# Two-block attention model on one core: linear-attention chunks over more selection rounds, sparse pairs' projections moved into pair attention, pooling chain regrouped

## Chip, cores and metric

The kernel runs on one core of one Trainium2 chip. The metric is the device time of one execution in microseconds, given as the median of several runs.

## What is computed

The input is one sequence of 1024 tokens of width 1024, in float32. The first block has three mixers side by side on one projection of the normalised input: gated linear attention (GLA), sparse attention (DSA) and a pooling mixer. Their gated outputs are joined, projected and added to the input. Cut to what the change touches, the reference is:

```
# linear attention, chunks of 64 tokens, 4 heads
A = where(tril, qe @ ke.T, 0)                # within a chunk
S = decay * S + kd.T @ v                     # state from chunk to chunk
o_gla = A @ v + qe @ S
y_gla = rmsnorm(o_gla) * silu(gate)

# sparse attention, 6 heads of 64, query blocks of 128
score = sum_h relu(q_idx @ k_idx.T) * w_idx  # indexer, 4 heads of 32
idx = top_k(score where visible, 256)
y_dsa = softmax((q . k[idx]) / 8 + bias) @ v[idx] * silu(gate)

# pooling, windows 2, 4, 8, 16 on 64 channels each
y_pool = ((c - c shifted by w) / count - u) @ pool_w * scale * silu(gate)
```

The second block is a forgetting-attention layer and a dilated-attention layer, each with a gated side input, and a last norm. The change touches neither.

## The kernel before, in words

Each engine has a program of its own, written out by hand in one block per engine, and the engines meet at semaphores. What an engine does beside its main work is set by tables at the top of the file.

**Projections.** A weight tile of 128 columns is projected as two **half passes** of 512 tokens. Operands are split into a high and a low part, so one half pass is 8 contraction blocks of three matmuls, 24 matmuls of 128x512 (L907 to L909). A half pass may be cut into two **pieces** of 12 matmuls. POOL (GpSimd) splits each weight tile in the order of the passes (L780, L782) into one of two slots, and TensorE can't begin a tile before its split. In the first block, tiles 16 to 19 are q, k, v and gate of DSA's first head pair, 20 to 23 those of the second, 24 to 27 those of the third. The list `PAIR_HALVES` orders ten units of a pair: q0, q1, k0, k1, v0, v1 (half passes), X0 (four transposes of v, L947), g0, X1, g1.

**Selection.** VectorE picks the 256 best keys for query blocks 2 to 7, one block after another; blocks 5 to 7 go through `threshold()`. It counts how many scores lie above a candidate (L2319), adjusts the candidate with two small instructions (L2340, L2341) and repeats. Round 0 is the first count, 1 to 8 are the coarse rounds, 9 to 31 the fine ones; a tail with a scan over the row (L2347 to L2350) ends the block. After every round `beside(i, r)` may run other VectorE work: a chunk of linear attention (`GLA_ROUNDS`; L2229 masks, L2235 updates the state), a gated GLA output (`TURNED_AT`; L2249) or one of `pieces` (such as `pool_outputs`, L2258).

**Linear attention on TensorE.** `gla_step(n)`, n = 0 to 15, handles two chunks of one head pair. The state that VectorE writes for a chunk is waited for by the next step (L1085). Half passes of the first pairs are put between the parts of a step.

**After linear attention, on TensorE.** Four half passes of pair 0, `turn_output(0)` and `(1)` (transposes of the GLA output, L1143), then for n = 2 to 5 one unit of pair 0 and `turn_output(n)`. `turn_output(n)` waits until VectorE has done n - 1 gated outputs, since it writes over a bank that `gated_outputs(n - 2)` reads. Then come the last units of pair 0, units of pairs 1 and 2 with `pool_products(0)` and `(1)` (L1153) among them, `bias_tables` (L1048), and pair attention.

**Pooling on POOL.** `first_windows` waits for all six turns (`pool.wait_ge(GL["ot"], 6)`). Then come `pooled(0)`, two more window steps and `pooled(1)`; the table `between` names ahead of which weight tile's split each stands. `pooled(b)` scales two halves of 64 partitions (L843) and subtracts the input (L845). Its result feeds `pool_products(b)`, that feeds `pool_outputs(b)` on VectorE, and `bias_tables` waits for all four of those outputs.

**Pair attention.** For each DSA head pair TensorE writes the scores of two query blocks (L1221) with projection units behind each, and then loops over eight query blocks: scores, transposes (L1235), values (L1250), spread (L1258), with projection pieces of a later pair between them (`pair_units`). The first scores of a pair's second head bank wait for VectorE (L2418), which comes there only when all blocks are selected.

Of the kernel before, what the change touches and what calls it, by code (L numbers as in the profile page):

```python
# [12 lines left out]
ALU = mybir.AluOpType  # L13
# [153 lines left out]
def slot_passes():  # L167
# [17 lines left out]
    def gated():  # L185
# [20 lines left out]

IDX_STEPS = {4: (6, 0), 5: (6, 1), 6: (6, 2), 7: (6, 3),
             12: (7, 0), 13: (7, 1), 14: (7, 2), 15: (7, 3)}
GLA_ROUNDS = {4: range(12, 32, 2), 5: range(0, 32, 2), 6: range(0, 12, 2)}
TURNED_AT = {(6, 24): 0, (6, 25): 1, (6, 27): 2, (6, 29): 3, (6, 30): 4, (7, 1): 5}  # L210
LATE_SCALES = ((5, 2), (5, 3))
RESIDUAL_TURNS = ((0,), (1,), (2,), (3,), (4,), (5,), (6, 7), ())

# [4 lines left out]
def pair_units(kind, p, t):  # L218

    def unit(n, part=None):  # L220
        return (n // 2, n % 2, part)
    if kind == "fox":
        n = t if t < 6 else t + 2
        return ([unit(7)] if t == 6 else []), unit(n, 0), unit(n, 1), ([unit(6)] if t == 5 else [])
    n = (4 if p == 0 else 8) + t // 4
    turned = [unit(6 + t // 3)] if p == 1 and t in (0, 3) else []
    return turned, (unit(n, t // 2 % 2) if t % 2 else None), None, []


def units_done(units):  # L230
# [79 lines left out]
def build(nc, a):  # L310
    ctx = ExitStack()
    with ctx:
# [453 lines left out]
        def _(pool):  # L766
# [51 lines left out]
            def gates(which):  # L818

                for n in which:  # L820
                    z = gg[:, n] if n < 3 else pg[:, n - 3]
                    pool.wait_ge(GL["gate"], n + 1)
                    pool.tensor_tensor(z, z, gb_x[:, n % 2], ALU.mult).then_inc(GL["mmul"], 1)
# [9 lines left out]
            def pooled(b, dst, other, done, n):  # L833

                pool.wait_ge(windows, done)
                pool.wait_ge(w_split, n)
                for u, src in enumerate((dst, other)):
                    rows = slice(64 * u, 64 * u + 64)
                    pool.tensor_tensor(src[rows, 0:16], src[rows, 0:16], pfix[rows, b, 0:16], ALU.mult).then_inc(windows, 1)
                pool.wait_ge(windows, done + 2)  # L840
                for u, src in enumerate((dst, other)):
                    rows = slice(64 * u, 64 * u + 64)
                    pool.tensor_scalar(dst[rows, :], src[rows, :], pfix[rows, b, 16:17], None, ALU.mult).then_inc(windows, 1)  # L843
                pool.wait_ge(windows, done + 4)
                pool.tensor_tensor(dst, dst, pu[:, b], ALU.subtract).then_inc(GL["pool"], 1)  # L845

# [20 lines left out]
            def heads(i, h0):  # L867
                for h in (h0, h0 + 1):
# [2 lines left out]
            between = {3: (lambda: heads(3, 0), lambda: heads(3, 2)), 5: (bias_negative,), 6: (lambda: heads(4, 0),),  # L871
                       7: (lambda: heads(4, 2), to_chunk_end), 9: (lambda: heads(5, 0), decayed_keys), 10: (lambda: heads(5, 2),),
                       14: (lambda: heads(6, 0), lambda: heads(6, 2)), 17: (lambda: heads(7, 0), lambda: heads(7, 2)),
                       19: (lambda: gates((0, 1, 2)),), 20: (lambda: gates((3, 4)),), 21: (first_windows,),
                       22: (lambda: pooled(0, win_a, win_b, 4, 22),), 23: (second_windows,),
                       24: (third_windows, lambda: pooled(1, win_c, win_b, 16, 24))}

            last = slot_passes()
            pool.wait_ge(ones_in, 16)
# [24 lines left out]
        def _(pe):  # L904
# [287 lines left out]
            def pair_attention(kind, base, first):  # L1192
# [16 lines left out]
                def one(p, turn_, follow):  # L1209
# [61 lines left out]
                        pe.wait_ge(pass_free[half], p * NB + (first + NB))  # L1271
                    scores(0, 0)
                    if kind == "dsa" and p == 0:
                        project(2, [(b, half, None) for b, half in PAIR_HALVES[2:3]])
                    if follow and kind == "fox":
                        project(next_pair(kind, p), [pair_units(kind, p, 0)[1]])
                    elif kind == "fox":
                        spread(NT - 1, p - 1)
                    scores(1, 0)
                    if kind == "dsa" and p == 0:  # L1280
                        project(2, [(b, half, None) for b, half in PAIR_HALVES[3:4]])
                    if p > 0 and (follow or kind == "dsa"):
                        spread(NT - 1, p - 1)
                    for i in range(NT):
# [33 lines left out]
                if kind == "dsa":  # L1318
                    project(0, halves[0:4])
                    turn_output(0)  # L1320
                    turn_output(1)
                    for n in range(2, 6):
                        project(0, halves[n + 2:n + 3])
                        turn_output(n)
                    project(0, halves[8:])
                    project(1, halves[0:4])
                    pool_products(0)
                    project(1, halves[4:])
                    project(2, halves[0:2])
                    pool_products(1)  # L1330
                    bias_tables()
                    pe.wait_ge(IX["relu"], IDX_H * (NT - 2))
                else:
                    project(0, halves[2:])
                    pe.wait_ge(FC["cum"], 1)
                    later(pe, NF, "back", 2 * KB)
# [251 lines left out]
        def _(act):  # L1588
# [220 lines left out]
            def attention(kind, base, rows):  # L1809
# [48 lines left out]
                def pair(p, turn_, follow):  # L1858
# [25 lines left out]

                    exp(0)
                    if kind == "dsa" and p == 0:
                        projected(2, 2, [(b, half, None) for b, half in PAIR_HALVES[2:4]])
                    if p > 0:
                        store(p - 1)
                    for half in range(2):  # L1890
# [73 lines left out]
                if kind == "dsa":  # L1964
                    inverse_roots()
                    projected(0, 0, halves[0:1])
                    normed(0, 4)
                    projected(0, 0, halves[1:2])
                    normed(4, 8)
                    gates((0, 1))  # L1970
                    projected(0, 0, halves[2:4])
                    gates((2, 3))
                    projected(0, 0, halves[4:6])
                    gates((4,))
                    projected(0, 0, halves[6:])
                    projected(1, 1, halves[0:4])
                    store_gla()
                    projected(1, 1, halves[4:5])
                    load_bias()
                    projected(1, 1, halves[5:])  # L1980
                    act.wait_ge(GL["mmul"], 5)
                    projected(2, 2, halves[0:2])
                    for b in range(2):
                        store_pool(b)
                    bias_tables()
                else:
                    if kind == "fox":
                        projected(0, 0, halves[2:4])
                        decay(0, 0)
                    projected(0, 0, halves[4:])  # L1990
# [151 lines left out]
        def _(dve):  # L2142
# [120 lines left out]
            def beside(i, r):  # L2263

                nonlocal chunk
                pieces = {(2, 14): lambda: indexer_weights(obanks[0], 4, NT, 3), (3, 7): log_gates, (3, 10): gate_sums, (3, 18): decayed_queries,
                          (4, 8): chunk_keys, (6, 13): inverse_roots, (7, 13): lambda: pool_outputs(0), (7, 26): lambda: pool_outputs(1)}
                if (i, r) in pieces:
                    pieces[i, r]()
                if r in GLA_ROUNDS.get(i, ()):  # L2270
# [34 lines left out]
            def threshold(i, w, z):  # L2305
# [36 lines left out]
                    beside(i, 9 + k)  # L2342
                small(dve.tensor_scalar(z, z, cand, side, ALU.subtract, ALU.mult))
                count(0.0, over, ALU.is_gt)
                small(dve.tensor_scalar(over, over, float(TOPK), None, ALU.subtract))
                small(dve.tensor_scalar(flag, z, 0.0, None, ALU.is_equal))
                small(dve.tensor_tensor_scan(flag, ones[:, 0:1].broadcast_to([P, w]), flag, over, ALU.mult, ALU.add))  # L2347
                small(dve.scalar_tensor_tensor(flag, z, 0.0, flag, ALU.is_equal, ALU.mult))
                small(dve.tensor_tensor(flag, z, flag, ALU.is_lt))
                dve.tensor_scalar(flag, flag, NEG, None, ALU.mult).then_inc(IX["sel"], 1)  # L2350
# [477 lines left out]
```

## Time and profile before

| | |
|---|---|
| median of 3 runs | 2902.96 us (2902.62 to 2904.70) |
| the profiled execution, its own time | 2900.97 us |
| its span in the trace | 2899.2 us |
| TensorE busy | 2788.4 us (96% of the span), 16908 matmuls |
| VectorE busy | 1167.8 us (40%) |
| ScalarE busy | 903.2 us (31%) |
| POOL busy | 1025.4 us (35%) |
| mean granted TensorE clock | 0.98 of full speed |

TensorE is busy for nearly the whole span, but the average hides that the stages differ: in the first 470 us VectorE is the engine with the fullest schedule. All times below are microseconds from the start of the span.

### The profile page before, as it was taken

What the parts mean: (1) busy time and instruction counts of PE and PEld (TensorE: products, weight loads), DVE (VectorE), ACT (ScalarE), POOL (GpSimd) and SP (SyncE); (2) the same over time, 40 slices, a digit from 0 to 9 for tenths busy, and PEclk for the clock granted to TensorE, in tenths of its full rate; (3) what the DMA queues carried; (4) which work ended last, traced back from release to release, by engine and by line L of the source; (5) the groups of instructions that cost most, each with busy time, mean ns of one, the idle gap of its engine ahead of it and who ended that gap; (6) DMA issues with size and microseconds to landing.
All of it is one profiled execution on the core that took longest, in us unless ns stands there. A gap on an engine that the chain in (4) does not pass through costs nothing.

```text
span 2899.2 us, 41295 instructions
## 1 busy us (share of the span) xinstructions
PE 2788.4 (96%) x16908; PEld 2168.4 (75%) x16908; DVE 1167.8 (40%) x2954; ACT 903.2 (31%) x1701; POOL 1025.4 (35%) x447
## 2 busy tenths in 40 slices
PE   7999898899999999998999999999999999999998
PEld 5766675677777777776887878888888888887787
DVE  7987897556433334335345011111112121114423
ACT  5322413552333433434123222222222222214112
POOL 2532491133322222223542433333333323333542
PEclk9999899999999999999999999999999999999999
DMA  4110021121211111112221111111111111114211
GB/s 116 37 30 23 22 72 56 66 74 38 67 38 38 51 52 52 52 44 88 66 72 56 54 44 37 44 45 44 37 48 48 37 45 44 44 37 146 66 51 66
DMA packets 221335, 155.57 MB, mean 54 GB/s; under 512 B 25254, under 2 KB 207948, under 8 KB 221020
## 3 DMA queue, kind: packets, MB, share of 16 engines
q1 hardware_dynamic: 210076, 122.55, 14.6%
q10 hardware_dynamic: 11072, 30.39, 3.0%
q8 instruction: 134, 2.20, 0.3%
q14 instruction: 53, 0.43, 0.0%
HBM read 133.45 MB, written 19.47 MB: 53 GB/s over the span
## 4 chain that ended last, share of the span: by engine, by line
PE 50%; DVE 1%; issue 1%; ACT 1%; DMA 0%; ACTq 0%; DVEq 0%
PE proj L907 14%; PE proj L909 14%; PE proj L908 14%; PE out L1426 2%; PE score L1374 1%; PE score L1404 1%; PE score L1383 1%; PE proj L947 1%; PE out L908 0%; PE out L907 0%; PE out L909 0%; PE out L1393 0%; DMA y_scratch<-arena 0%; DVE arena L2406 0%; DVE arena L2533 0%
## 5 line engine op out<-in xcount | busy, mean ns | idle before, releaser
L907 PE MATMUL proj<-act_hi,w_hi 128*128 128x512 f32 x2560 | 1032.2, 403 | 10.5 <-ACT hT L1849 4.4
L909 PE MATMUL proj<-act_hi,w_lo 128*128 128x512 f32 x2560 | 1004.4, 392 | 0.0
L908 PE MATMUL proj<-act_lo,w_hi 128*128 128x512 f32 x2560 | 1003.8, 392 | 0.0
L780 POOL TENSOR_TENSOR w_hi<-w_raw,ones 128x1024 fp32r<-128x1024 f32 x175 | 420.8, 2404 | 1587.6 <-PE proj L909 1585.9
L907 PEld LDWEIGHTS proj<-act_hi,w_hi 128*128 128x128 f32 x2560 | 485.3, 190 | 123.6 <-issue 17.8
L909 PEld LDWEIGHTS proj<-act_hi,w_lo 128*128 128x128 f32 x2560 | 484.6, 189 | 104.7
L908 PEld LDWEIGHTS proj<-act_lo,w_hi 128*128 128x128 f32 x2560 | 485.9, 190 | 95.6 <-issue 0.2
L782 POOL TENSOR_TENSOR w_lo<-w_raw,w_hi 128x1024 fp32r<-128x1024 f32 x175 | 433.3, 2476 | 13.7
L1849 ACT ACTIVATE arena<-proj 128x512 f32<-128x512 f32 x236 | 175.9, 754 | 662.7 <-PE proj L909 638.7
L2533 DVE SCALAR_TENSOR_TENSOR arena<-arena,score 128x256 f32<-128x256 f32 (+1 forms) x192 | 76.1, 427 | 718.1 <-PE score L1374 677.3
L1875 ACT ACTIVATE arena<-score 128x512 f32<-128x512 f32 (+3 forms) x264 | 115.7, 487 | 194.2 <-PE score L1235 194.1
L2406 DVE CUSTOM_DVE_ANT_0 arena<-arena,score 128x512 f32<-128x512 f32 (+3 forms) x160 | 80.9, 543 | 215.4 <-PE score L1221 215.4
L1865 ACT ACTIVATE arena<-arena 128x256 f32<-128x256 f32 (+7 forms) x176 | 135.2, 770 | 93.7 <-DVE arena L2427 55.3
L1235 PEld LDWEIGHTS score<-ident,arena 128*128 128x128 f32 x792 | 87.0, 142 | 80.9 <-issue 39.4
L1849 ACT ACTIVATE hT<-proj 128x512 f32<-128x512 f32 x78 | 66.3, 851 | 246.3 <-PE proj L909 238.2
L1235 PE MATMUL score<-ident,arena 128*128 128x128 f32 x792 | 119.9, 285 | 10.1 <-ACT arena L1865 9.4
L2319 DVE TENSOR_SCALAR_CACHE_REDUCE arena<-arena 128x768 bf16<-128x768 f32 (+2 forms) x99 | 113.0, 1141 | 3.2
L1221 PE MATMUL score<-arena 64*128 64x512 f32 (+3 forms) x432 | 100.2, 541 | 5.6 <-DVE arena L2427 2.2
L907 PE MATMUL proj<-res_parts,w_hi 128*128 128x512 f32 x256 | 99.8, 390 | 0.0
L909 PE MATMUL proj<-res_parts,w_lo 128*128 128x512 f32 x256 | 99.6, 389 | 0.0
L908 PE MATMUL proj<-res_parts,w_hi 128*128 128x512 f32 x256 | 99.6, 389 | 0.0
L1250 PE MATMUL out<-arena 128*64 128x128 f32 x1296 | 87.9, 281 | 9.6 <-ACT arena L1875 9.6
(292 smaller groups left out, 2994.0 us busy)
## 6 DMA issues: line engine op xcount, KB each, us to landing
w_raw<-dil_w_in_dram SPq DMA_DIRECT2D x80, 512.0 KB, 3.7
w_raw<-fox_w_in_dram SPq DMA_DIRECT2D x32, 512.0 KB, 4.1
w_raw<-w_in_dram SPq DMA_DIRECT2D x23, 512.0 KB, 3.8
y_scratch<-arena ACTq DMA_DIRECT2D x21, 512.0 KB, 3.7
act_lo<-y_scratch SPq DMA_DIRECT2D x21, 512.0 KB, 6.2
arena<-decay_scratch ACTq DMA_DIRECT2D x16, 512.0 KB, 5.7
w_raw<-ple_w_gate_dram SPq DMA_DIRECT2D x16, 512.0 KB, 3.7
arena<-x_dram SPq DMA_DIRECT2D x12, 512.0 KB, 4.7
```

Source lines behind the costliest of these rows:

```text
L780: pool.tensor_tensor(hi, raw, one.unsqueeze(1).broadcast_to([P, KB, P]), ALU.mult).then_inc(w_hi_done, 1)
L782: pool.tensor_tensor(lo, raw, hi.bitcast(F32), ALU.subtract).then_inc(w_split, 1)
L907: pe.matmul(bank, hi, a_hi, start=first, stop=False)
L908: pe.matmul(bank, hi, a_lo, start=False, stop=False)
L909: return pe.matmul(bank, lo, a_hi, start=False, stop=last)
L1221: mm = pe.matmul(score[:, 0, hh * 512:hh * 512 + w], Q["q"][0][rows, i * P:(i + 1) * P], Q["k"][0][rows, lo:lo + w], start=True, stop=True)
L1235: mm = pe.transpose(score[:, 1, hh * 512 + b * P:hh * 512 + (b + 1) * P], R["p"][hh][i % 2][:, (b0 + b) * P:(b0 + b + 1) * P], ident[:, :])
L1250: mm = pe.matmul(obanks[i % 2][cols, 0:P], Q["v"][0][:, b0 + b, cols], R["pT"][hh][:, q % 2, b * P:(b + 1) * P], start=(b0 + b == 0), stop ...
L1849: act.activation(dst, src, ACT.Copy, scale=scale if role == "q" else 1.0).then_inc(pass_free[half], 1)
L1865: act.activation(R["p"][hh][i % 2][:, 0:width], R["p"][hh][i % 2][:, 0:width], ACT.Exp, bias=R["st"][:, s:s + 1], scale=-1.0, accum_out=R[ ...
L1875: act.activation(R["pT"][hh][:, q % 2, 0:nb * P], score[:, 1, hh * 512:hh * 512 + nb * P], ACT.Copy).then_inc(S["te"], 1)
L2319: small(dve.tensor_scalar(flag, z, least, None, op, ALU.add, accum_out=into))
```

## The change

Four things are edited; the lines of the changed kernel lie one or a few below those of before.

1. `GLA_ROUNDS`: block 5 takes 14 chunks (16 before), about two in five rounds instead of one in two; block 6 takes 8 (6 before), between rounds 1 and 21. Rounds 32 and 33 are two new places in the tail. `inverse_roots` moves from (6, 13) to (6, 24).
2. `TURNED_AT`: gated output 0 moves from (6, 24) to (6, 33), the tail of block 6, and outputs 1 to 5 to rounds 0, 7, 11, 12 and 15 of block 7 (before, only the last was in block 7). The two `pool_outputs` move from rounds 13 and 26 of block 7 to 25 and 32.
3. Projections: of 18 half passes behind linear attention and ahead of the loop of pair 0, 14 stay. Pair 1's X and gate units take the two places beside the first scores, where pair 2's k was. Pair 2's q and k go into the loop of pair 0, one piece on each of eight steps (before: a piece on each odd step). Pair 2's v and gate go into the loop of pair 1 in the same way. So each of these two loops gets four pieces more. ScalarE's evacuations follow.
4. POOL: `pooled(0)` stands ahead of tile 21's split, and the two later window steps and `pooled(1)` all ahead of tile 22's (before they were spread ahead of 22, 23 and 24). The scaling instruction gets a second operation, a multiplication by 1.0.

```diff
-GLA_ROUNDS = {4: range(12, 32, 2), 5: range(0, 32, 2), 6: range(0, 12, 2)}
-TURNED_AT = {(6, 24): 0, (6, 25): 1, (6, 27): 2, (6, 29): 3, (6, 30): 4, (7, 1): 5}
+GLA_ROUNDS = {4: range(12, 32, 2), 5: (0, 3, 5, 8, 10, 13, 15, 18, 20, 23, 25, 28, 30, 33), 6: (1, 4, 7, 9, 12, 15, 18, 21)}
+TURNED_AT = {(6, 33): 0, (7, 0): 1, (7, 7): 2, (7, 11): 3, (7, 12): 4, (7, 15): 5}
...
-    n = (4 if p == 0 else 8) + t // 4
-    turned = [unit(6 + t // 3)] if p == 1 and t in (0, 3) else []
-    return turned, (unit(n, t // 2 % 2) if t % 2 else None), None, []
+    if p == 0:
+        return [], unit(t // 2, t % 2), None, []
+    turned = [unit(4 + t // 2)] if t in (4, 6) else []
+    return turned, unit(4 + t // 2 if t < 4 else 6 + t // 2, t % 2), None, []
...
-                    pool.tensor_scalar(dst[rows, :], src[rows, :], pfix[rows, b, 16:17], None, ALU.mult).then_inc(windows, 1)
+                    pool.tensor_scalar(dst[rows, :], src[rows, :], pfix[rows, b, 16:17], 1.0, ALU.mult, ALU.mult).then_inc(windows, 1)
...
-                       19: (lambda: gates((0, 1, 2)),), 20: (lambda: gates((3, 4)),), 21: (first_windows,),
-                       22: (lambda: pooled(0, win_a, win_b, 4, 22),), 23: (second_windows,),
-                       24: (third_windows, lambda: pooled(1, win_c, win_b, 16, 24))}
+                       19: (lambda: gates((0, 1, 2)),), 20: (lambda: gates((3, 4)),),
+                       21: (first_windows, lambda: pooled(0, win_a, win_b, 4, 21)),
+                       22: (second_windows, third_windows, lambda: pooled(1, win_c, win_b, 16, 22))}
...
                     scores(0, 0)
                     if kind == "dsa" and p == 0:
-                        project(2, [(b, half, None) for b, half in PAIR_HALVES[2:3]])
+                        project(1, [(b, half, None) for b, half in PAIR_HALVES[6:8]])
...
                     scores(1, 0)
                     if kind == "dsa" and p == 0:
-                        project(2, [(b, half, None) for b, half in PAIR_HALVES[3:4]])
+                        project(1, [(b, half, None) for b, half in PAIR_HALVES[8:]])
...
                     project(0, halves[8:])
-                    project(1, halves[0:4])
+                    project(1, halves[0:2])
                     pool_products(0)
-                    project(1, halves[4:])
-                    project(2, halves[0:2])
+                    project(1, halves[2:5])
                     pool_products(1)
+                    project(1, halves[5:6])
                     bias_tables()
...
-                          (4, 8): chunk_keys, (6, 13): inverse_roots, (7, 13): lambda: pool_outputs(0), (7, 26): lambda: pool_outputs(1)}
+                          (4, 8): chunk_keys, (6, 24): inverse_roots, (7, 25): lambda: pool_outputs(0), (7, 32): lambda: pool_outputs(1)}
...
                 count(0.0, over, ALU.is_gt)
+                beside(i, 32)
...
                 small(dve.tensor_tensor_scan(flag, ones[:, 0:1].broadcast_to([P, w]), flag, over, ALU.mult, ALU.add))
+                beside(i, 33)
```

On POOL, behind `pooled(0)`, the order before was this (L843 and L845 are `pooled(0)`, L780 and L782 the split of tile 22, L828 and L829 the second window step, and the last two rows the split of tile 23):

```order
L843 TENSOR_SCALAR arena<-arena 64x1024
L845 TENSOR_TENSOR arena<-arena 128x1024 [waits pool_windows]
L780 TENSOR_TENSOR w_hi<-w_raw,ones 128x1024 [waits w_loaded0,pass_done1]
L782 TENSOR_TENSOR w_lo<-w_raw,w_hi 128x1024 [waits w_hi_done]
L828 COPY arena<-arena 128x1 [waits pool_windows]
L829 TENSOR_TENSOR arena<-arena 128x1023
L828 COPY arena<-arena 128x2 [waits pool_windows]
L829 TENSOR_TENSOR arena<-arena 128x1022
L780 TENSOR_TENSOR w_hi<-w_raw,ones 128x1024 [waits w_loaded1,pass_done1]
L782 TENSOR_TENSOR w_lo<-w_raw,w_hi 128x1024 [waits w_hi_done]
```

Now the split of tile 22 (the last two rows) stands behind the third window step and `pooled(1)`:

```order
L829 COPY arena<-arena 128x4 [waits pool_windows]
L830 TENSOR_TENSOR arena<-arena 128x1020
L829 COPY arena<-arena 64x8 [waits pool_windows]
L830 TENSOR_TENSOR arena<-arena 64x1016
L840 TENSOR_TENSOR arena<-arena 64x16 [waits w_split,pool_windows]
L840 TENSOR_TENSOR arena<-arena 64x16
L844 TENSOR_SCALAR arena<-arena 64x1024 [waits pool_windows]
L844 TENSOR_SCALAR arena<-arena 64x1024
L846 TENSOR_TENSOR arena<-arena 128x1024 [waits pool_windows]
L781 TENSOR_TENSOR w_hi<-w_raw,ones 128x1024 [waits w_loaded0,pass_done1]
L783 TENSOR_TENSOR w_lo<-w_raw,w_hi 128x1024 [waits w_hi_done]
```

So tile 22 passed from the third split ahead of the pooling's end to the place behind all of it. On VectorE the fourth gated output, for which the last turn waits, stood in the fine rounds of block 6 (128x896 is a count of block 6; L2249 is a gated output):

```order
L2249 SCALAR_TENSOR_TENSOR arena<-out,arena 128x512 [waits gla_mmul,gla_ot,idx_top]
L2319 TENSOR_SCALAR arena<-arena 128x896
L2340 TENSOR_SCALAR arena<-arena 128x1 [waits idx_top]
L2341 TENSOR_SCALAR arena<-arena 128x1 [waits idx_top]
L2249 SCALAR_TENSOR_TENSOR arena<-out,arena 128x512 [waits gla_mmul,gla_ot,idx_top]
```

Now it and the fifth stand in the fine rounds of block 7 (128x1024 is a count of block 7):

```order
L2342 TENSOR_SCALAR arena<-arena 128x1 [waits idx_top]
L2250 SCALAR_TENSOR_TENSOR arena<-out,arena 128x512 [waits gla_mmul,gla_ot,idx_top]
L2320 TENSOR_SCALAR arena<-arena 128x1024
L2341 TENSOR_SCALAR arena<-arena 128x1 [waits idx_top]
L2342 TENSOR_SCALAR arena<-arena 128x1 [waits idx_top]
L2250 SCALAR_TENSOR_TENSOR arena<-out,arena 128x512 [waits gla_mmul,gla_ot,idx_top]
```

The fourth gated output is thus behind the whole tail of block 6 and eleven rounds of block 7.

## Rows read from the trace of the kernel before

**Rows 1.** VectorE's waits in block 5: what waited, for what, us, times, longest.
```profile
DVE arena L2235 <- PE out L1088: 8.3, 9, 2.6
DVE hT L2229 <- PE score L1074: 7.4, 5, 2.4
DVE hT L2229 <- issue: 2.2, 1, 2.2
```

**Rows 2.** VectorE's waits from 302.2 to 334, the chunks of block 6.
```profile
DVE arena L2235 <- PE out L1088: 3.3, 3, 2.3
DVE hT L2229 <- PE score L1074: 3.0, 2, 2.2
```

**Rows 3.** VectorE's timeline: start, us, engine, line, operation, out<-in, shapes.
```profile
256.83 0.66 DVE L2235 SCALAR_TENSOR_TENSOR arena<-arena,hT,out 48x96 f32<-48x96 f32 x2
257.52 1.01 DVE L2319 TENSOR_SCALAR_CACHE_REDUCE arena<-arena 128x768 bf16<-128x768 f32 x1
...
259.14 1.01 DVE L2319 TENSOR_SCALAR_CACHE_REDUCE arena<-arena 128x768 bf16<-128x768 f32 x1
...
302.30 1.09 DVE L2319 TENSOR_SCALAR_CACHE_REDUCE arena<-arena 128x896 bf16<-128x896 f32 x1
...
362.20 0.75 DVE L2249 SCALAR_TENSOR_TENSOR arena<-out,arena 128x512 f32<-128x512 f32 x1
...
385.12 3.16 DVE L2348 SCALAR_TENSOR_TENSOR arena<-arena 128x896 bf16<-128x896 f32 x1
...
391.96 1.22 DVE L2319 TENSOR_SCALAR_CACHE_REDUCE arena<-arena 128x1024 bf16<-128x1024 f32 x1
...
412.18 1.28 DVE L2319 TENSOR_SCALAR_CACHE_REDUCE arena<-arena 128x1024 bf16<-128x1024 f32 x1
...
414.07 1.28 DVE L2319 TENSOR_SCALAR_CACHE_REDUCE arena<-arena 128x1024 bf16<-128x1024 f32 x1
...
463.51 1.23 DVE L2348 SCALAR_TENSOR_TENSOR arena<-arena 128x1024 bf16<-128x1024 f32 x1
...
466.38 0.48 DVE L2418 TENSOR_TENSOR arena<-score,arena 128x128 f32<-128x128 f32 x2
```

**Rows 4.** TensorE's timeline at the sixth turn (L1143) and an X unit (L947).
```profile
377.33 0.60 PE L1143 MATMUL out<-ident,arena 128*128 128x128 f32 x4
377.77 0.60 PE L947 MATMUL proj<-ident,arena 128*128 128x128 f32 x4
```

**Rows 5.** Windows view, POOL's four pooling stretches (378.38 to 432.80): their sum.
```profile
sum 42.13, PE 39.88 PEld 31.89 DVE 39.99 ACT 4.80 POOL 40.95; mean PE 9.97 PEld 7.97 DVE 10.00 ACT 1.20 POOL 10.24
```

**Rows 6.** Groups of POOL from 334 to 475: busy us, mean ns | idle before.
```profile
L843 POOL TENSOR_SCALAR arena<-arena 64x1024 f32<-64x1024 f32 x4 | 11.7, 2928 | 0.4
L829 POOL TENSOR_TENSOR arena<-arena 128x1023 f32<-128x1023 f32 x2 | 3.8, 1894 | 0.0
```

**Rows 7.** TensorE's timeline up to the loop of pair 0 (in brackets the idle before).
```profile
443.90 1.88 PE L1153 MATMUL out<-arena 128*128 128x512 f32 x4
448.93 4.70 PE L1048 MATMUL out<-arena 128*128 128x256 f32 x12 [3.16 <-DVE arena L2258]
454.20 0.49 PE L1221 MATMUL score<-hT 64*128 64x128 f32 x4 [0.56 <-ACT arena L1654]
...
466.91 1.23 PE L1221 MATMUL score<-hT 64*128 64x256 f32 x4 [6.55 <-DVE arena L2418]
...
474.61 0.38 PE L1235 MATMUL score<-ident,arena 128*128 128x128 f32 x2
```

**Rows 8.** TensorE's timeline around one projection piece in the loop of pair 0.
```profile
478.44 0.27 PE L1258 MATMUL out<-ident,arena 128*128 128x128 f32 x1
...
481.40 0.66 PE L1250 MATMUL out<-arena,hT 128*64 128x128 f32 x8
```

**Rows 9.** Windows view, loops of pair 0 and pair 1: window, length, busy us of each engine.
```profile
474.60:519.60 45.00, 40.63 (x314) 27.70 (x312) 25.61 (x99) 24.86 (x56) 8.19 (x4) 1.00 0.11 36
519.60:569.40 49.80, 44.76 (x330) 30.23 (x328) 28.50 (x115) 26.34 (x61) 4.68 (x3) 0.97 0.06 21
```

More of the change, by code:

```diff
@@ L1886, in pair @@
                     if kind == "dsa" and p == 0:
-                        projected(2, 2, [(b, half, None) for b, half in PAIR_HALVES[2:4]])
+                        projected(1, 1, [(b, half, None) for b, half in PAIR_HALVES[6:]])
                     if p > 0:
@@ L1975, in attention @@
                     projected(0, 0, halves[6:])
-                    projected(1, 1, halves[0:4])
+                    projected(1, 1, halves[0:2])
                     store_gla()
+                    projected(1, 1, halves[2:4])
+                    load_bias()
+                    store_pool(0)
                     projected(1, 1, halves[4:5])
-                    load_bias()
-                    projected(1, 1, halves[5:])
+                    store_pool(1)
+                    projected(1, 1, halves[5:6])
                     act.wait_ge(GL["mmul"], 5)
-                    projected(2, 2, halves[0:2])
-                    for b in range(2):
-                        store_pool(b)
                     bias_tables()
```

## The prediction

> **What bounds the kernel now.** I read the summary first: TensorE is busy 96% of the span, so half passes that only change place gain nothing; what can change is TensorE's idle time around them. Then I read VectorE's waits [rows 1, 2] and its timeline [rows 3] for the pace of the selection, and TensorE's timeline from the last turn to the loop of pair 0 [rows 4, 7]. The reader is to see two things. First, in blocks 5 and 6 VectorE waits for TensorE's linear attention: 8.3 + 7.4 + 2.2 = 17.9 in block 5 [rows 1] and 3.3 + 3.0 = 6.3 in block 6 [rows 2]. Second, ahead of the pair loops TensorE waits for VectorE: 3.16 for the pooled output and 6.55 for the selection, which ends at 466.4; the loop of pair 0 starts at 474.6, 8.2 later [rows 3, 7]. POOL's pooling chain is hidden before: its splits come between its steps. The windows of the two loops [rows 9] show what room they have for more projection work: 45.00 - 40.63 = 4.4 idle in pair 0 and 49.80 - 44.76 = 5.0 in pair 1.
>
> **Step 1, the selection is faster.** Before, block 5 does two chunks in four rounds and waits 17.9 / 8 = 2.2 per pair of chunks. Now it has five rounds for them. One round of block 5 is 1.62 (259.14 - 257.52, rows 3), which fills the wait but for about 0.6 in each of seven steps; 4.1 stays and 13.8 goes. Two chunks move to block 6, at 0.7 (256.83 to 257.52) to 1.1 each, 1.8 together. Block 5 ends at 302.3 - 13.8 - 1.8 = 286.7. Block 6 lasted 391.96 - 302.30 = 89.7; its waits of 6.3 go, as its chunks too are spread; it gets the two chunks (+1.8) and loses four of five gated outputs at 0.75 (-3.0): 82.2, so it ends at 368.9, about 23 sooner. By itself that is a gain; block 7 gets four gated outputs more (+3.0), so without new waits the selection would end at 368.9 + 74.4 + 3.0 = 446.3, 20.1 sooner. `inverse_roots` and the two new places in the tail issue nothing of length; I cost them at nothing, as VectorE does them in the time already counted.
>
> **Step 2, the sixth turn comes later.** It waits for gated output 3, now at round 11 of block 7. Round 8 ended before at 412.18, 20.2 into the block, and held one gated output, as it does now at round 0. Three fine rounds of 414.07 - 412.18 = 1.88 bring it to 25.9; gated output 2 at round 7 adds 0.75. So output 3 ends at 368.9 + 25.9 + 0.75 + 0.75 = 396.3 and the turn at 396.7, against 377.8 before [rows 4]. TensorE, in order, has nothing to put in: it waits for outputs 0, 2 and 3 some 19 in all. What queues behind is all of pairs 1 and 2, and POOL's `first_windows`.
>
> **Step 3, POOL's chain is now exposed.** From the sixth turn POOL must do all window steps, both `pooled` and two splits before tile 22 is ready. The four stretches of before hold just that work: 42.1 [rows 5]. The scaling instruction has changed form. One operation took 2.93 [rows 6]. With two I bound it from below by half of the two-input addition of like length, 0.95 (half of 1.89, one input for two), and from above by twice the old, 5.86. I take 2.4, between the addition's 1.89 and the old 2.93, as it is the same read and write with no second tensor: four of them save 2.1, and the chain is 40.0. Tile 22 is split at 396.7 + 40.0 = 436.7. TensorE meanwhile does X (0.4, rows 4), g1, q0, q1, `pool_products(0)` (1.9, rows 7), k0 and k1. A piece takes 2.96 [rows 8], a half pass 5.8 (two, less the spread that the row holds): 0.4 + 3 x 5.8 + 1.9 + 2 x 5.8 = 31.3, so it is ready at 428.0 and waits 8.7 for pair 1's v0.
>
> **Step 4, to the loop.** v0 ends at 443.6, with 1.1 extra: after the wait of 6.55 in rows 7, scores and half pass took 7.70 (466.91 to 474.61) where 0.8 + 5.8 were due. `pool_products(1)` ends at 445.5; VectorE, at round 32 near 438, waits for it some 7 and gives back a part of step 1. Then v1 451.3; the bias tables and first scores (4.7 + 0.5) 456.5; X and g0 462.7; scores 463.5; X and g1 469.7. The selection, ended by about 455, no longer holds TensorE. The loop of pair 0 starts at 469.7 instead of 474.6: **-4.9**, though four half passes, 23 of TensorE's work, were taken out ahead of it.
>
> **Step 5, the pairs are longer.** Each of the loops of pairs 0 and 1 gets four pieces, 4 x 2.96 = 11.8. Those go partly into idle time of the loop. Bounds: none (+23.6 for both) and all (11.8 - 4.4 and 11.8 - 5.0, so +14.2). I take 60% of it, 2.7 and 3.0, since some idle lies at the ends of a loop or in steps that had a piece already: **+9.1 and +8.8**. ScalarE's evacuations move along; ScalarE is busy 24.86 of 45.00 there [rows 9] and hides them. X units keep their number.
>
> **Sum:** -4.9 + 9.1 + 8.8 = +13.0. The profiled execution took 2900.97 (span 2899.2), so 2914.0 in its terms; the median of the runs lies 2.0 above it, and in its terms I forecast **2916**.
>
> **The rivals.**
>
> *The scaling is short* (rival B). If a second operation takes the instruction to a faster form of 0.95, the chain is 34.2, and 5.8 are gained on the forecast: +7.2, 2910. For it: at 64 partitions 2.93 is long beside a two-input addition over 128 partitions at 1.89 [rows 6], so there is something to gain. Against: nothing in the trace shows a short form. The Trainium skill (GPSIMD Engine Reference, section 4.1, Engine selection) has GpSimd at about line rate with one tensor input and some two times slower than VectorE with two; by that rule the one-input scaling should be the quicker of the two, and it gives this rival's sum. This trace disagrees for the old form, 2.93 for one input against 1.89 for two.
>
> *The selection's end sets the loop's start* (rival C, the other side). Place: TensorE's wait for tile 22. If the split is done by about 422.6, 14 sooner than forecast, TensorE's own path no longer bounds: selection end 446.3 plus 8.2 gives 454.5, -20.1; with pieces filling all the idle (+14.2) the sum is -5.9 and the time 2897. It needs the rest of step 1's waits gone (4.1), a quick block tail (3.16 at 385.12, against 1.23 at 463.51 for more elements: two such instructions, 3.9; rows 3) and the short scaling (5.8) together: 13.8. Short of that the chain decides, and the time lies between the two. Against: the turn and 40 of POOL in a row are an order written in the code.
>
> *The spread doesn't take the waits away* (rival D). If VectorE's chunks still wait as in rows 1 and 2, since TensorE's steps are then the bound, blocks 5 and 6 end 20 later, and the turn, tile 22 and the loop with them: +33, 2936. Against: 1.62 more per step where 2.2 was waited.
>
> *The second operation doubles the scaling* (rival E): 5.86 each, 13.8 more in the chain than forecast: +26.8, 2930. Two operations as two passes over the data would do it; nothing shows it.
>
> **How the numbers follow.** The forecast has 0.54, B 0.20, C 0.14, D 0.05, E 0.07. A measurement of this kernel can tell about 0.2%, 5.8, from no change, so faster is below 2897.2 and slower above 2908.8. Of the forecast's chance I give 0.44 to slower and 0.10 to same (a short tail and fuller loops together take it to +5); of B 0.08, 0.10 and 0.02 to slower, same and faster; of C 0.10 to faster, 0.04 to same; D and E are slower. Together: faster 0.12, same 0.24, slower 0.64. The range 2899 to 2928 reaches from most of C to most of the forecast's upper bounds (no idle filled, +5.7 more, and a scaling at the old 2.93, +2.1) and leaves out D, half of E and the faster part of C, some 0.18.
>
> **What would show it.** Step 1: VectorE's waits in block 5 near 4 and none in block 6; block 7's first count near 369. Step 2: the sixth turn near 397, TensorE waiting for L2250 some 19. Step 3: the scaling's mean, near 2.4; TensorE waiting for POOL's split ahead of pair 1's v0, some 9. Step 4: the first transposes of pair 0 near 470, with VectorE waiting for `pool_products(1)`. Step 5: loops near 54 and 58.6. The forecast is wrong if the split of tile 22 comes before TensorE is through k1, or if the loops take the pieces with no more than 3 each.

## The result, and the profile after

The changed kernel takes 2919.58 us (median of 4 runs, 2917.63 to 2924.29) against 2903.81 for the kernel before: 1.0056 times as long, 95% interval 1.0040 to 1.0072, so it is slower by 15.8. The profiled execution took 2918.94, its span is 2917.1: 18.0 more than the profiled execution of before. Where these 18 lie, by what TensorE does first in each stretch (us from the start of the span):

| | before | changed | later by |
|---|---|---|---|
| sixth turn | 377.3 | 398.9 | +21.5 |
| loop of pair 0 begins | 474.6 | 468.4 | -6.2 |
| loop of pair 1 begins | 519.6 | 524.9 | +5.3 |
| loop of pair 2 begins | 569.4 | 590.5 | +21.1 |
| end of span | 2899.2 | 2917.1 | +17.9 |

So ahead of the pair loops the change gains, and the two loops take 27.3 more than before. Some 3 us come back behind the loops, in instructions that the change doesn't touch. In this execution 3.9 of the delay is there before any changed instruction is reached; the windows view of the first kernel, then of the changed one, shows where it begins (window, length, busy us by engine, granted clock):

```profile
23.70:30.60 6.90, 5.81 (x34) 5.09 (x35) 6.47 (x8) 5.30 (x9) 4.46 (x3) 1.00 0.67 60
```

```profile
23.70:30.60 6.90, 5.81 (x18) 4.97 (x19) 6.44 (x7) 4.26 (x8) 4.45 (x3) 0.51 0.65 59
```

In the same time TensorE does 34 matmuls at a granted clock of 1.00 and 18 at 0.51, that is near the lower of its two levels (1.2 instead of 2.4 GHz), in the same part of the program. The kernel before did not meet this stretch of half clock in its profiled execution; other profiles below did. Counted from behind it, the loop of pair 0 comes 10.1 sooner. Code that no edit touches differs between profiles later too: from its first L960 (L961 here) to its last L1235 (L1236) TensorE took 660.9 in the kernel before, 657.3 in the changed one and 663.2 in one of the experiments. So the 18.0, and any difference of two whole profiles, is not taken as finer than a few us.

**The selection.** VectorE's waits for linear attention in the changed kernel, from 205.8 on, answer to [rows 1, 2]:

```profile
DVE arena L2236 <- PE out L1089: 3.8, 7, 1.2
DVE hT L2230 <- issue: 2.2, 1, 2.2
DVE hT L2230 <- PE score L1075: 1.8, 2, 1.3
```

These are 7.8, but block 5 begins only at 209.9 here, and a wait of 1.2 of the first row lies ahead of it. So the 24.2 of blocks 5 and 6 have become 6.6, of them 5.0 in block 5. Block 7 begins at 371.1, some 21 sooner than before, although the start was 3.9 late.

**The turns and POOL's chain.** TensorE's waits from 250 to 480:

```profile
PE out L1144 <- DVE arena L2250: 20.5, 3, 14.6
PE proj L908 <- ACT hT L1850: 3.6, 3, 2.3
PE proj L908 <- POOL w_lo L783: 3.4, 1, 3.4
```

POOL's timeline, its first step, the scaling and the end of tile 22's split, answers to [rows 5, 6]:

```profile
399.58 0.19 POOL L829 COPY arena<-arena 128x1 f32<-128x1 f32 x1 [21.14 <-PE out L1144]
...
404.46 2.34 POOL L844 TENSOR_SCALAR arena<-arena 64x1024 f32<-64x1024 f32 x2
...
430.87 2.35 POOL L783 TENSOR_TENSOR w_lo<-w_raw,w_hi 128x1024 fp32r<-128x1024 f32 x1
```

The turns cost 20.5, forecast as 19. The scaling takes 1.13 each by the mean of its group (the row has two of them in 2.34, with the gap between), against 2.93 before and 2.4 in the forecast. So tile 22 is ready 33.6 after POOL's first step and TensorE waits only 3.4 for it.

**To the loop.** TensorE's timeline there answers to [rows 7]; L948 is pair 1's X unit, and the first L908 behind it is g0:

```profile
451.87 0.49 PE L1222 MATMUL score<-hT 64*128 64x128 f32 x4 [0.57 <-ACT arena L1655]
452.30 0.66 PE L948 MATMUL proj<-ident,arena 128*128 128x128 f32 x4
455.21 0.47 PE L908 MATMUL proj<-act_hi,w_hi 128*128 128x512 f32 x1 [2.26 <-ACT hT L1850]
...
460.83 0.70 PE L1222 MATMUL score<-hT 64*128 64x256 f32 x4
...
468.39 0.38 PE L1236 MATMUL score<-ident,arena 128*128 128x128 f32 x2
```

There is a wait of 2.26 here that the prediction did not have: g0 waits until ScalarE has read out X. VectorE's timeline shows that the selection isn't behind it here (L2353 is its last instruction, L2421 the first of pair attention):

```profile
448.86 2.46 DVE L2353 TENSOR_SCALAR arena<-arena 128x1024 bf16<-128x1024 bf16 x1
452.51 0.49 DVE L2421 TENSOR_TENSOR arena<-score,arena 128x128 f32<-128x128 f32 x2 [1.20 <-PE score L1222]
```

The selection ends at 451.3, and VectorE then waits 1.20 for TensorE's first scores. ScalarE reads X out only behind the exponential of those scores; the first experiment shows what that order costs when the scores come early.

**The pair loops** answer to [rows 9] (windows view):

```profile
468.39:524.87 56.48, 51.48 (x360) 36.24 (x359) 28.39 (x99) 25.85 (x58) 12.95 (x6) 1.00 0.07 20
524.87:590.53 65.66, 57.58 (x378) 40.11 (x377) 31.82 (x115) 27.31 (x63) 9.48 (x5) 0.95 0.12 41
```

TensorE's idle time in them was 4.4 and 5.0; now it is 56.48 - 51.48 = 5.0 and 65.66 - 57.58 = 8.1. On balance the pieces filled nothing, and the idle time grew. One place in the loop of pair 1, on POOL and on VectorE, shows a reason:

```profile
548.65 2.35 POOL L781 TENSOR_TENSOR w_hi<-w_raw,ones 128x1024 fp32r<-128x1024 f32 x1 [21.61 <-PE proj L910]
551.08 2.41 POOL L783 TENSOR_TENSOR w_lo<-w_raw,w_hi 128x1024 fp32r<-128x1024 f32 x1
```

```profile
549.56 1.72 DVE L2437 CUSTOM_DVE_ANT_0 arena<-arena 128x256 f32<-128x256 f32 x1
551.21 0.08 DVE L2437 DVE_READ_ACCUMULATOR2_ANT arena<- 128x1 f32 x1
551.21 2.56 DVE L2437 CUSTOM_DVE_ANT_0 arena<-arena 128x256 f32<-128x256 f32 x1
...
562.61 0.48 DVE L2437 CUSTOM_DVE_ANT_0 arena<-arena 128x256 f32<-128x256 f32 x1
```

L2437 adds the bias to the last 256 columns of a query block and takes their maximum; alone it takes 0.48 (562.61). Here each of the first two ends just after an instruction of a weight split ends (551.0, 553.5). The exponential on ScalarE waits for it, and TensorE for the exponential: 1.84 at 554.79.

### The profile page after: what moved, and what is told of

Read it like the earlier page. It is cut to its first block, busy times and chain, and to the rows that moved or that the text cites. A ratio compares the mean times of both kernels' runs of the same rounds, so it can differ in the third digit from the quotient of the medians.

```text
span 2917.1 us, 41294 instructions
## 1 busy us (share of the span) xinstructions
PE 2793.0 (96%) x16908; PEld 2170.4 (74%) x16908; DVE 1171.3 (40%) x2954; ACT 902.8 (31%) x1701; POOL 1020.4 (35%) x447
## 4 chain that ended last, share of the span: by engine, by line
PE 50%; DVE 1%; issue 1%; ACT 1%; DMA 0%; ACTq 0%; DVEq 0%
PE proj L908 14%; PE proj L910 13%; PE proj L909 13%; PE out L1427 2%; PE score L1375 1%; PE score L1405 1%; PE score L1384 1%; PE proj L948 1%; PE out L909 0%; PE out L908 0%; PE out L910 0%; PE out L1394 0%; DMA y_scratch<-arena 0%; DVE arena L2409 0%; DVE arena L2536 0%
## 5 line engine op out<-in xcount | busy, mean ns | idle before, releaser
L908 PE MATMUL proj<-act_hi,w_hi 128*128 128x512 f32 x2560 | 1037.3, 405 | 15.9 <-ACT arena L1850 5.4
L908 PEld LDWEIGHTS proj<-act_hi,w_hi 128*128 128x128 f32 x2560 | 487.7, 191 | 129.9 <-issue 18.7
L1850 ACT ACTIVATE arena<-proj 128x512 f32<-128x512 f32 x236 | 175.9, 754 | 654.0 <-PE proj L910 630.0
L1866 ACT ACTIVATE arena<-arena 128x256 f32<-128x256 f32 (+7 forms) x176 | 135.1, 770 | 87.9 <-DVE arena L2430 54.6
L1236 PEld LDWEIGHTS score<-ident,arena 128*128 128x128 f32 x792 | 86.3, 141 | 86.4 <-issue 44.7
L1850 ACT ACTIVATE hT<-proj 128x512 f32<-128x512 f32 x78 | 66.3, 851 | 270.2 <-PE proj L910 257.2
L1236 PE MATMUL score<-ident,arena 128*128 128x128 f32 x792 | 118.9, 283 | 15.3 <-ACT arena L1866 14.7
L908 PE MATMUL proj<-res_parts,w_hi 128*128 128x512 f32 x256 | 99.8, 390 | 0.0
```

Of the source, the lines that this page charges most:

```text
L908: pe.matmul(bank, hi, a_hi, start=first, stop=False)
L1236: mm = pe.transpose(score[:, 1, hh * 512 + b * P:hh * 512 + (b + 1) * P], R["p"][hh][i % 2][:, (b0 + b) * P:(b0 + b + 1) * P], ident[:, :])
L1850: act.activation(dst, src, ACT.Copy, scale=scale if role == "q" else 1.0).then_inc(pass_free[half], 1)
L1866: act.activation(R["p"][hh][i % 2][:, 0:width], R["p"][hh][i % 2][:, 0:width], ACT.Exp, bias=R["st"][:, s:s + 1], scale=-1.0, accum_out=R[ ...
```

## The experiments

**Turns early.** The changed kernel with gated outputs where the turns allow them:

```diff
-TURNED_AT = {(6, 33): 0, (7, 0): 1, (7, 7): 2, (7, 11): 3, (7, 12): 4, (7, 15): 5}
+TURNED_AT = {(6, 31): 0, (6, 32): 1, (6, 33): 2, (7, 0): 3, (7, 1): 4, (7, 2): 5}
...
-(7, 25): lambda: pool_outputs(0), (7, 32): lambda: pool_outputs(1)
+(7, 14): lambda: pool_outputs(0), (7, 21): lambda: pool_outputs(1)
```

> The changed kernel with the six gated outputs put as soon as the turns allow (tail of block 6 and rounds 0 to 2 of block 7), and the two pool_outputs at rounds 14 and 21 of block 7. Theory (the turns wait for VectorE, 20.5 us of TensorE in the changed kernel, and POOL's chain starts with the last turn): sixth turn near 374 instead of 399, tile 22 near 408, no waits at the turns; then the end of the selection bounds, so the loop of pair 0 starts near 456 instead of 468: 12 faster than the changed kernel, 2907. Rival (the turns are hidden behind the selection, and its end bounds in the changed kernel too): the loop starts within 3 of 468, 2919.

Measured: 2921.34, 1.0051 of before (1.0037 to 1.0065), so nothing is gained; the theory (2907) missed, and the rival, a loop start within 3 of 468, came true. The turn did come at 375.8, and the bias tables at 427.0 instead of 447.7. But the loop of pair 0 began at 467.8. TensorE's and ScalarE's timelines:

```profile
431.65 0.65 PE L948 MATMUL proj<-ident,arena 128*128 128x128 f32 x4
452.26 0.76 PE L908 MATMUL proj<-act_hi,w_hi 128*128 128x512 f32 x1 [19.96 <-ACT hT L1850]
```

```profile
450.75 0.40 ACT L1866 ACTIVATE arena<-arena 128x128 f32<-128x128 f32 x1 [18.28 <-DVE arena L2437]
...
451.54 0.57 ACT L1850 ACTIVATE hT<-proj 128x512 f32<-128x512 f32 x1
```

X and g0 use the same bank, so g0 waits for ScalarE to read X out (L1850). That stands in ScalarE's order behind `exp(0)` (L1866), which needs the selection. In the kernel before, k0 and k1 stood here, one in each bank, and k0 waited for nothing. So in the changed kernel two paths end at nearly the same time: turns, POOL and bias tables, and the end of the selection with two half passes after it. In the changed kernel the first is the later one, by the 1.20 that VectorE waits; with early turns the second decides.

**The same, X first.** If that is the bound, moving the evacuation must free it:

```diff
+                    if kind == "dsa" and p == 0:
+                        projected(1, 1, [(b, half, None) for b, half in PAIR_HALVES[6:8]])
                     exp(0)
                     if kind == "dsa" and p == 0:
-                        projected(1, 1, [(b, half, None) for b, half in PAIR_HALVES[6:]])
+                        projected(1, 1, [(b, half, None) for b, half in PAIR_HALVES[8:]])
```

> The kernel e1_turns_early (2921), where ScalarE also evacuates the first X and gate units of pair 1 ahead of the first exponential of pair 0 instead of behind it. Theory (e1 gained nothing, since the gate unit uses the bank of the X unit, whose evacuation stands in ScalarE's order behind the exponential that waits for the selection: TensorE waited 20.0 for it): that wait goes, one half pass comes ahead of the selection's end, the loop of pair 0 starts near 460 instead of 468: 8 faster than e1, 2913. Rival (the selection's end bounds in another way): within 2 of e1.

Measured: 2913.59 (1.0032, 1.0019 to 1.0044). TensorE's timeline:

```profile
428.72 0.47 PE L908 MATMUL proj<-act_hi,w_hi 128*128 128x512 f32 x1 [0.78 <-ACT hT L1850]
...
445.65 1.22 PE L1222 MATMUL score<-hT 64*128 64x256 f32 x4 [11.24 <-DVE arena L2423]
...
456.56 0.38 PE L1236 MATMUL score<-ident,arena 128*128 128x128 f32 x2
```

g0 now waits 0.78, the second scores wait for the selection itself, and the loop begins at 456.6. (This execution is 3.5 earlier than that of turns early already at the start of block 5; the medians of the two kernels differ by 7.8.) So the early turns gain once g0 is no longer blocked. X first without the early turns was not run; the wait that it could take away in the changed kernel is 2.26.

**Projections back.** The changed kernel with the projections as before, and the kernel before with the projections as changed:

```diff
                     scores(0, 0)
                     if kind == "dsa" and p == 0:
-                        project(1, [(b, half, None) for b, half in PAIR_HALVES[6:8]])
+                        project(2, [(b, half, None) for b, half in PAIR_HALVES[2:3]])
...
-                    project(1, halves[0:2])
+                    project(1, halves[0:4])
                     pool_products(0)
-                    project(1, halves[2:5])
+                    project(1, halves[4:])
+                    project(2, halves[0:2])
                     pool_products(1)
-                    project(1, halves[5:6])
```

(`pair_units` and ScalarE's evacuations go with it, as in the change's diff; the other kernel has the reverse edit on the kernel before.)

> The changed kernel with the projections where they were before (18 half passes ahead of the loop of pair 0, pieces on odd steps only); rounds, turns and POOL as changed. Theory (a piece in the pair loops costs more than its own 2.96 us, the loops got 27 longer by 23.6 of work): loops back at 45 and 50, that is 27 less, and 21 more ahead of them, since four half passes of 5.7 come after turns that are as late as in the changed kernel: 2913. Rival (the pairs' cost is as forecast, 18, the rest of the 27 is accident of that execution): 2923.

> The kernel before with the projections moved as in the change and nothing else. Theory: ahead of the loops nothing is won, as the selection still ends at 466 and TensorE waits for it some 28 us before the second scores; the loops become 56 and 66: 27 slower than before, 2930. Rival (pieces fill idle time as forecast, 18): 2921. A second rival (four half passes fewer ahead of the loop start it sooner): below 2912.

Measured: 2914.44 (1.0034, 1.0022 to 1.0047) and 2936.61 (1.0113, 1.0099 to 1.0128). Windows of the two loops, first with the projections back, then with the projections alone:

```profile
484.83:529.81 44.98, 40.61 (x312) 27.68 (x311) 25.61 (x99) 24.85 (x56) 8.17 (x4) 1.00 0.10 36
529.81:580.64 50.83, 45.93 (x330) 31.01 (x328) 28.50 (x115) 26.34 (x61) 4.71 (x3) 0.93 0.06 20
```

```profile
485.55:543.64 58.09, 53.10 (x360) 37.38 (x359) 28.38 (x99) 25.85 (x58) 12.95 (x6) 0.97 0.07 19
543.64:606.37 62.73, 54.65 (x378) 38.00 (x376) 31.81 (x115) 27.31 (x63) 9.47 (x5) 1.00 0.13 42
```

The loops go with the projections, whatever else is in the kernel: 95.8 with the old ones, 120.8 with the new (122.1 in the changed kernel, 94.8 before). So 25 to 27 is the price of eight pieces with their weight splits, and not an accident of one execution. With the projections back the loop of pair 0 begins at 484.8, 16.4 later than in the changed kernel, as the four half passes stand ahead of it again behind turns that are still late. The projections alone cost 32, 5 more than expected: TensorE waits 12.4 for X's evacuation there as well, and its loop of pair 0 begins at 485.6, not at 474.6. (About 4 of these 11 are again there from the start of the execution.) TensorE also waits 18.0 for `pooled` in that kernel, but ahead of the wait for X, which ends last.

**Splits apart.** The changed kernel, where POOL begins two splits only behind L2437 of a pair's fifth query block:

```diff
-                       22: (second_windows, third_windows, lambda: pooled(1, win_c, win_b, 16, 22))}
+                       22: (second_windows, third_windows, lambda: pooled(1, win_c, win_b, 16, 22)),
+                       26: (lambda: pool.wait_ge(AT["dsa"]["mx"], 10),), 28: (lambda: pool.wait_ge(AT["dsa"]["mx"], 26),)}
```

> The changed kernel, where POOL begins the splits of tiles 26 and 28 (at 487 and 549 in the changed kernel) only after VectorE has done the bias sums (L2437) of query block 4 of that pair, two waits more on POOL. Theory (the split beside L2437 makes it 2.14 us instead of 0.48, two of them in each loop, and TensorE waits for ScalarE behind them): L2437 all at 0.5, each loop 3 shorter, 6 faster than the changed kernel: 2913. Rival (the slack of the loop takes this up, the idle comes from the order of ScalarE's evacuations): less than 1.5 faster, 2918 to 2920.

Measured: 2914.22 (1.0032, 1.0019 to 1.0044), 5.4 under the changed kernel; the runs of the two just touch (2911.53 to 2918.51, and 2917.63 to 2924.29), so the trace has to carry the reading. The 26 instructions of 128x256 of this line took 18.1 in the changed kernel's loops and take 11.5 here, none above 0.49. The loops:

```profile
466.24:520.55 54.31, 51.70 (x360) 36.23 (x358) 27.25 (x99) 25.73 (x58) 12.94 (x6) 1.00 0.07 21
520.55:581.04 60.49, 54.86 (x378) 37.99 (x377) 30.67 (x115) 27.31 (x63) 9.45 (x5) 1.00 0.13 42
```

Idle time is 2.6 and 5.6, together 8.2 instead of 13.1: the collision was worth 4.9 of it, as the theory had it. The rest of the shorter loops is TensorE's busy time, 106.6 instead of 109.1, at a mean clock of 1.00 where it was 0.95 in the second loop; whether the wait brought that clock down isn't shown. With the collision gone the loops are 114.8, still 20.0 above the kernel before: eight pieces add 21.2 of busy time and fill 1.2 of idle.

**POOL's order back.** The changed kernel with `pooled` and the window steps spread ahead of tiles 21 to 24 as before:

```diff
-                       21: (first_windows, lambda: pooled(0, win_a, win_b, 4, 21)),
-                       22: (second_windows, third_windows, lambda: pooled(1, win_c, win_b, 16, 22))}
+                       21: (first_windows,),
+                       22: (lambda: pooled(0, win_a, win_b, 4, 22),), 23: (second_windows,),
+                       24: (third_windows, lambda: pooled(1, win_c, win_b, 16, 24))}
```

> The changed kernel with POOL's steps where they were before, spread ahead of tiles 21 to 24; all else as changed. Theory (the second pooled must now be done 33 after the last turn, and spread out it waits for the pass of k to free a slot): tile 22 near 419 and no wait for it, but the second pool_products near 446 instead of 440, and the loop of pair 0 up to 8 later: 2922 to 2927. Rival (the wait for tile 22, 3.4, is what the regrouping costs): 3 faster than the changed kernel, 2916.

Measured: 2927.27 (1.0082, 1.0068 to 1.0096). TensorE's waits no longer have tile 22, but this in its place:

```profile
PE out L1154 <- POOL arena L846: 9.8, 1, 9.8
```

L1154 is `pool_products`, L846 the end of `pooled`. Within this change, then, the denser chain is worth 7.7; the theory held, and the rival (2916) did not.

**The scaling alone**, in the kernel before:

```diff
-pfix[rows, b, 16:17], None, ALU.mult).then_inc(windows, 1)
+pfix[rows, b, 16:17], 1.0, ALU.mult, ALU.mult).then_inc(windows, 1)
```

> The kernel before with the two-operation scaling alone. Theory (short by itself, no matter of its place): 1.17 us each where it was 2.93, POOL's chain 7 shorter, but hidden: the time within 2 of before. Rival (it was short in the changed kernel because VectorE was less busy beside it): near 2.9 again.

Measured: 2903.46, 0.9998 of before (0.9989 to 1.0008). POOL's group from 330 to 475:

```profile
L843 POOL TENSOR_SCALAR arena<-arena 64x1024 f32<-64x1024 f32 x4 | 4.5, 1124 | 0.4
```

1.12 instead of 2.93 [rows 6], in the old place, and nothing gained where the chain is hidden. So the second operation makes the difference, and not the place.

**The rounds without the moved projections.** The kernel before with the new rounds, the short scaling and early turns, and one step of TensorE moved so that `pool_outputs` finds its input:

```diff
-GLA_ROUNDS = {4: range(12, 32, 2), 5: range(0, 32, 2), 6: range(0, 12, 2)}
-TURNED_AT = {(6, 24): 0, (6, 25): 1, (6, 27): 2, (6, 29): 3, (6, 30): 4, (7, 1): 5}
+GLA_ROUNDS = {4: range(12, 32, 2), 5: (0, 3, 5, 8, 10, 13, 15, 18, 20, 23, 25, 28, 30, 33), 6: (1, 4, 7, 9, 12, 15, 18, 21)}
+TURNED_AT = {(6, 31): 0, (6, 32): 1, (6, 33): 2, (7, 0): 3, (7, 1): 4, (7, 2): 5}
...
                     project(1, halves[4:])
-                    project(2, halves[0:2])
                     pool_products(1)
+                    project(2, halves[0:2])
...
-(6, 13): inverse_roots, (7, 13): lambda: pool_outputs(0), (7, 26): lambda: pool_outputs(1)
+(6, 24): inverse_roots, (7, 14): lambda: pool_outputs(0), (7, 27): lambda: pool_outputs(1)
```

> The kernel before with the changed rounds of linear attention and the scaling of two operations, gated outputs as early as the turns allow, pool_outputs at rounds 14 and 27 of block 7, and the second pool_products ahead of the two q half passes of pair 2; projections and POOL's order as before. Theory (the faster selection is worth its 20 only where TensorE has half passes to run until its end, and only k units, which wait for no evacuation of X, stand beside the first scores): loop of pair 0 near 461 instead of 474.6, loops at 45 and 50: 13 faster than before, 2891. Rival (VectorE or POOL bound again, as in e1): 2900 to 2905.

Measured: 2886.86 (0.9937, 0.9925 to 0.9950), faster than both kernels. TensorE's timeline:

```profile
445.90 0.49 PE L1221 MATMUL score<-hT 64*128 64x128 f32 x4 [0.56 <-ACT arena L1654]
452.22 0.70 PE L1221 MATMUL score<-hT 64*128 64x256 f32 x4 [0.19 <-DVE arena L2420]
458.43 0.38 PE L1235 MATMUL score<-ident,arena 128*128 128x128 f32 x2
```

The 6.55 for the selection [rows 7] is 0.19, and the loop begins 16 sooner. In "X first", with the same rounds and turns but the projections moved, TensorE waits 11.24 at this place and its loops are 123.1 instead of 95.8. So the half passes that the change took out are what TensorE needs to fill the time until the selection ends. How much of the gain is owed to the rounds and how much to the early turns was not run apart; the scaling alone gains nothing.

## Why the prediction came out as it did

The direction was right and the time came near, 2916 against 2919.58, but the nearness is partly luck: the way to the loop of pair 0 (steps 1 to 4) came out 5.2 better than forecast, counted without the 3.9 lost at the start of the execution, and step 5 came out 9.4 worse. Those 3.9 and the some 3 regained behind the loops nearly cancel.

- **Step 1** held in its sum, not in its parts. From the start of block 5 to that of block 7 it took 161.3 (186.1 before), forecast 163.1. The waits left in block 5 are 5.0 where 4.1 was forecast, and block 6, which was to have none, has some 1.5. Block 5 was still some 4 shorter than forecast and block 6 some 2 longer. The step took the tails of the blocks as unchanged, and they were not: the tail of block 5 ran beside a weight split on POOL before (its scan took 3.77) and beside nothing now (1.82), while POOL is busy beside the whole tail of block 6.
- **Step 2** held in time: sixth turn 398.9 (396.7), 20.5 of waits (19). But TensorE waited for outputs 0, 1 and 2 (2.0, 3.9 and 14.6), not for 0, 2 and 3. The half pass behind the longest of these waits began at 0.63 per matmul (granted clock 0.50) and ended at 0.39 (1.00); it was through just as output 3 was (398.8).
- **Step 3** had the place right and a term wrong: the scaling is 1.13, not 2.4. This is near the price of rival B (0.95), but the time is not B's: the chain ended 3.5 sooner than forecast and the loop only 1.3 sooner, 468.4 against 469.7. The rule that the prediction names from the Trainium skill (GPSIMD Engine Reference, section 4.1, Engine selection), one-input work at about line rate, fits the two-operation form (1.13 against 1.89 for two inputs) and not the old form (2.93).
- **Step 4** was right that the selection no longer holds TensorE, by 1.2: it ended at 451.3, and the first scores came later. What the step left out is that X is read out only behind `exp(0)`, which cost 2.26 here. With early turns the same order ties g0 to the end of the selection, so that two paths end together; early turns alone gained nothing, early turns with X first gained 6.0 against the changed kernel. VectorE's wait of 7 for `pool_products(1)` was 0.5. The near hit of the loop's start, 468.4 against 469.7, is luck: without the 3.9 at the start of the execution it would be 5.2 off.
- **Step 5** was the mis-sized term: +17.9 forecast, +27.3 measured. The assumption that pieces fill 60% of the idle time was wrong: with the splits apart they fill 1.2 of 9.4. More projections also mean more splits in the loops, which the step costed at nothing: 4.9 of idle time from L2437 behind POOL. The bound "none filled" (+23.6) was no bound for that reason. What remains, some 2.5 of busy time at a mean clock of 0.95 instead of 1.00, was not told apart.
- **Rival C** needed tile 22 split by 422.6, and it came at 433.2. It also counted 8.2 from the selection's end to the loop. When the turns are early and tile 22 comes at 412.4, the selection does set the loop's start, but X and g0 behind `exp(0)` make the distance 18 (the first L2421 at 449.9 to the loop at 467.8), and with the loops 27 longer no such time is reached. Rivals D and E fell with steps 1 and 3.

## What to carry to other kernels

A stage that one engine finishes sooner is worth only what the next engine has ready to run in that time; here the same change took away the half passes that would have filled it. Before a unit is moved to a place ahead of a late event, follow its bank and its evacuation as well as its inputs: an evacuation behind the event in another engine's order ties it to that event. Idle time inside a serial loop is not room for more work until it is known what it waits for, and each moved projection brings its weight split along, so place that too.

## What the runs showed of the hardware that was not expected

A scaling on GpSimd of 64x1024 float32 by a column took 2.93 us with one operation and 1.12 to 1.13 with a second one (a multiplication by 1.0), alone in the kernel before as well as in the changed one; why the one-operation form is so slow was not tried.

VectorE's 128x256 maximum with two SBUF inputs (L2437) took 0.48 us alone and 1.72 and 2.56 beside a GpSimd split, ending each time within 0.3 us of the end of a split instruction. The Trainium skill (SBUF — State Buffer, Who interferes with whom) has one port pair that VectorE and GpSimd share under an exclusive lock, and has a VectorE instruction with two SBUF inputs contend with a GpSimd instruction that reads SBUF; these rows agree. An instruction with one input showed it too: L2353 took 2.46 beside a split in the changed kernel, ending 0.3 behind it, and 0.43 with turns early, where no split ran beside it.
